# A two-layer hybrid-attention and expert-choice step: another order of the weight loads, a seventeenth slot, and a router that turns the raw rows

### What does this kernel compute?

```python
def trunk_layer(x, cond, p, lam_init, pos, ctx):
    mod = (jax.nn.silu(cond) @ p['w_ada'] + p['b_ada']).reshape(-1, 1, 6 * D_MODEL)
    shift1, scale1, gate1, shift2, scale2, gate2 = jnp.split(mod, 6, axis=-1)
    h = rmsnorm(x, p['norm1']) * (1.0 + scale1) + shift1
    y, own = attention_branches(h, p, lam_init, pos, ctx)   # MLA, GQA and differential attention, gated, @ w_out
    x = x + gate1 * y
    h = rmsnorm(x, p['norm2']) * (1.0 + scale2) + shift2
    x = x + gate2 * expert_choice_ffn(h, p)
    return x, own

def expert_choice_ffn(h, p):
    b, t, d = h.shape
    n = b * t
    cap = CAPACITY_FACTOR * n // N_EXPERTS
    xs = h.reshape(n, d)
    aff = jax.nn.softmax((xs @ p['w_router']).astype(jnp.float32), axis=-1)
    gate, idx = lax.top_k(aff.T, cap)
    xe = xs[idx]
    hg = jnp.einsum('ecd,edf->ecf', xe, p['w_gate'])
    hu = jnp.einsum('ecd,edf->ecf', xe, p['w_up'])
    ye = jnp.einsum('ecf,efd->ecd', jax.nn.silu(hg) * hu, p['w_down']) * gate[..., None].astype(h.dtype)
    out = jnp.zeros_like(xs).at[idx.reshape(-1)].add(ye.reshape(-1, d))
    return out.reshape(b, t, d)
```

### Which lines change?

- The order of the loads is another one. In layer 0 the slots of `gain2` and of `ada 0` are the first twelve, and the second loads of the first eight of these slots follow at once, ahead of the five slots that open during and after `out`. In layer 1 all 17 slots are filled in turn. The pairs are the same ones, in the order in which their slots come free.
- The second gate's rows are kept in 512 columns at 33536: the 96 partitions that use them hold the half row of their own stream and half. Four broadcast loads of 96 x 2 KB in all take the place of one of 1 MB. Slot 16 takes loads like the other slots.
- In layer 0 TensorE computes `gain2` and the first four blocks of `ada 0` ahead of `out`, and the last four behind the router's matmuls and among the gathers. In layer 1 `gain2` lies around the third transpose.
- The transposes ahead of the router take the residual rows as they are, not the normed ones. The scale goes into the router's weights (`WA`), the shift into a row of 16 logits for each stream (`WB`, from ten small matmuls), and the row's norm is applied to the logits. The copies out of PSUM are plain copies of 128 x 512.
- Five of the eight gathers for the sample, and in layer 1 six, stand ahead of the last position transposes; before, all stood behind them.

The diff, cut to its core:

```diff
@@ -215,17 +215,15 @@
         ahead = [(layer, ("gain2", u)) for u in range(4)]
         if layer + 1 < DEPTH:
             ahead += [(layer + 1, ("ada", 0, k)) for k in range(KC)]
-        alone = ahead.pop(0)
         experts = [("expert", n) for n in range(ALL_EXP)]
-        singly = [8, 9, 10] + at[0:2] + [15, 11] + at[2:4] + [12, 13] + at[4:8] + [14]
-        for n, slot in enumerate(2 * singly):
+        sooner, later, last_open = [8, 9, 10, 16] + at[0:2] + [15, 11], at[2:4] + [12, 13], at[4:8] + [14]
+        turn = sooner + later + last_open if layer + 1 == DEPTH else sooner + last_open + later
+        for slot in (sooner + later if layer + 1 < DEPTH else turn) + turn:
             of, unit = ahead.pop(0) if ahead else (layer, experts.pop(0))
             put(of, [unit], [slot])
-            if n == 2:
-                put(alone[0], [alone[1]], [16])
-        pairs = [sorted(at[n:n + 2]) for n in range(0, 8, 2)]
-        assert all(b == a + 1 for a, b in pairs)
-        turn = [[9, 10], pairs[0], [11], pairs[1], [12], [13, 8], pairs[2], pairs[3], [15, 14]]
+        pairs = [sorted(at[n:n + 2]) for n in range(0, 8, 2)] + [[9, 10], [13, 8], [15, 14]]
+        assert all(b == a + 1 for a, b in pairs[:4])
+        turn = sorted(pairs + [[11], [12], [16]], key=lambda group: max(turn.index(slot) for slot in group))
         n = 0
         while experts:
...
-        G2 = at(24032, 2, D)
+        G2 = at(33536, BF)
...
+        WA = at(o, 2, KC, NE)
+        WB = at(o + 668, 2, NE)
+        WB2 = at(o + 700, NE)[0:2]
...
+        rows_out, gain_out, g1_in, g2_in = sem("rows_out", 32), sem("gain_out", 64), sem("g1_in", 16), sem("g2_in", 64)
+        x1_half, x1_ok, silu_ok = sem("x1_half", NT), sem("x1_ok", NT), sem("silu_ok", NE)
+        shift_mm, shift_ok = sem("shift_mm", 2), sem("shift_ok", 2)
...
-            return PS[:, (4, 5, 6, 7, 1, 3, 4, 5)[c] if g == 0 else 6 + c % 2]
+            return PS[:, (5, 6, 7, 3, 1, 4, 5, 6)[c] if g == 0 else 6 + c % 2]
...
-        def h2_pieces(n):
-
-            t = LATE[n]
-            for c in range(KC):
-                yield c, min(t, 1), P * t, P * t + P, PS[:, 2 * n + c // 4, P * (c % 4):P * (c % 4) + P]
-
-        def h2_dve_chunk(c):
-            return c >= 4
...
                         .then_inc(gain_out.s, 16)
                 pool.wait_ge(gain_out.s, gain_out.at(l, 64))
-                pool.wait_ge(sqd_mm.s, sqd_mm.at(l, 1))
-                pool.dma_start(G2.rearrange("p s n -> p (s n)"), rows[l, 1].to_broadcast([P, 2 * D])).then_inc(g2_in.s, 16)
+                for h in range(2):
+                    for s, lo, hi in ((1, 0, CAP_S), (0, CAP_S, CAP)):
+                        row = rows[l, 1][:, D * s + BF * h:D * s + BF * h + BF]
+                        pool.dma_start(G2[64 * h + lo:64 * h + hi], row.to_broadcast([hi - lo, BF])).then_inc(g2_in.s, 16)
                 assert links[0] == POOL_LINKS, ("POOL_LINKS", links[0])
 
...
 
                 act.wait_ge(h2_mm.s, h2_mm.at(l, n + 1))
-                for c, s, lo, hi, ps in h2_pieces(n):
-                    if not h2_dve_chunk(c):
-                        ins = nc.scalar.activation(H2[:, c], ps, ACT.Identity, scale=AA[:, 1, s, c:c + 1],
-                                                   bias=MODC[:, s, 24 + c:25 + c])
-                ins.then_inc(h2_act.s, 1)
+                nc.scalar.copy(H2[:, 0:4].rearrange("p c n -> p (c n)"), PS[:, 2 * min(n, 1)]).then_inc(h2_act.s, 1)
 
...
                     act.wait_ge(x1_ok.s, x1_ok.at(l, n + 1))
                     nc.scalar.activation(XN2[:, t], X[:, t], ACT.Square, accum_out=ST[:, t:t + 1])\
                         .then_inc(ss_t.s, 1)
+                    h2_out(l, n)
                     act.wait_ge(ms_t.s, ms_t.at(l, n + 1))
                     nc.scalar.activation(RS[:, t:t + 1], RS[:, t:t + 1], ACT.Sqrt).then_inc(root_t.s, 1)
                     if n >= 1:
-                        nc.scalar.activation(WARM, AA[:, 1, 0, 0:1], ACT.Exp, scale=0.0)
-                    h2_out(l, n)
-                    if n >= 1:
+                        nc.scalar.activation(WARM[:, n:n + 1], AA[:, 1, 0, 0:1], ACT.Exp, scale=0.0)
                         act.wait_ge(logit_ok.s, logit_ok.at(l, n))
                         of = LG[:, STREAMS[n - 1][0]:STREAMS[n - 1][-1] + 1]
                         nc.scalar.activation(of, of, ACT.Exp).then_inc(aexp_ok.s, 1)
                     if n == 1:
-                        nc.scalar.activation(WARM, AA[:, 1, 0, 0:1], ACT.Sqrt, scale=0.0)
-
-                nc.scalar.activation(WARM, AA[:, 1, 0, 0:1], ACT.Sigmoid, scale=0.0)
+                        nc.scalar.activation(WARM[:, 0:1], AA[:, 1, 0, 0:1], ACT.Sqrt, scale=0.0)
...
-                        ins = nc.vector.tensor_scalar(H2[:, c], ps, AA[:, 1, s, c:c + 1],
-                                                      MODC[:, s, 24 + c:25 + c], ALU.mult, ALU.add)
-                ins.then_inc(h2_dve.s, 1)
+                nc.vector.tensor_copy(H2[:, 4:8].rearrange("p c n -> p (c n)"), PS[:, 2 * min(n, 1) + 1]).then_inc(h2_dve.s, 1)
...
+                    dve.wait_ge(aa_ok.s, aa_ok.at(l, 1))
+                    for s in range(2):
+                        nc.vector.tensor_tensor(WA[:, s], WR, AA[:, 1, s].rearrange("p (k o) -> p k o", o=1)
+                                                .to_broadcast([P, KC, NE]), ALU.mult)
 
...
                 nc.vector.scalar_tensor_tensor(out=OT2, in0=OT2, scalar=SUB, in1=RSD, op0=ALU.mult,
                                                op1=ALU.mult).then_inc(ot2_ok.s, 1)
+                dve.wait_ge(shift_mm.s, shift_mm.at(l, 1))
+                nc.vector.tensor_copy(WB2, PS[0:2, 4, 0:NE]).then_inc(shift_ok.s, 1)
                 for c in range(KC):
                     branch(l, ("br2", c))
-
+                    if c == 0:
+                        dve.wait_ge(shift_mm.s, shift_mm.at(l, 2))
+                        nc.vector.tensor_copy(WB, PS[:, 4, 32:32 + 2 * NE].rearrange("p (s e) -> p s e", s=2))\
+                            .then_inc(shift_ok.s, 1)
+
+                def gain_rows():
+
+                    dve.wait_ge(gain_mm.s, gain_mm.at(l, 1))
+                    nc.vector.tensor_tensor(ROW0[:, 0:256], PS[:, 5 if ahead else 4, 0:256], BR[:, BF:BF + 256], ALU.add)\
+                        .then_inc(gain_row.s, 1)
+
+                ahead = l + 1 < DEPTH
                 dve.wait_ge(g1_in.s, g1_in.at(l, 16))
                 nc.vector.memset(AFT, 1.0)
+                if ahead:
+                    gain_rows()
                 def residual(i):
 
                     t = LATE[i]
@@ -1253,9 +1258,13 @@
                                                        op1=ALU.mult).then_inc(user_dve.s, 1)
                         dve.wait_ge(user_dve.s, user_dve.at(l, evacuated(n)))
                         ins = nc.vector.tensor_tensor(x, x, TMP[:, h], ALU.add)
+                        ins.then_inc((x1_half, x1_ok)[h].s, 1)
                         if (i, h) == (1, 0):
                             h2_out(l, 0)
-                    ins.then_inc(x1_ok.s, 1)
+                    if i == 2:
+                        positions_out(0)
+                        dispatch_part(0, 1, 2).then_inc(early_ok.s, 1)
+                        h2_out(l, 2)
 
...
+                    ps = PS[:, 0, 0:nt * NE].rearrange("p (t e) -> p t e", t=nt)
                     lg, st, rs = LG[:, t0:t0 + nt], ST[:, t0:t0 + nt], RS[:, t0:t0 + nt]
-                    link(nc.vector.reduce_max(st, ps, AX), l)
+                    for n in range(nt):
+                        ins = nc.vector.scalar_tensor_tensor(out=lg[:, n], in0=ps[:, n], scalar=rs[:, n:n + 1],
+                                                             in1=WB[:, 1 - i], op0=ALU.mult, op1=ALU.add)
+                    link(ins, l)
+                    link(nc.vector.reduce_max(st, lg, AX), l)
                     top = st.rearrange("p (t o) -> p t o", o=1).to_broadcast([P, nt, NE])
-                    nc.vector.tensor_tensor(lg, ps, top, ALU.subtract).then_inc(logit_ok.s, 1)
+                    nc.vector.tensor_tensor(lg, lg, top, ALU.subtract).then_inc(logit_ok.s, 1)
                     dve.wait_ge(aexp_ok.s, aexp_ok.at(l, i + 1))
...
                 positions(0)
                 residual(2)
-                positions_out(0)
-                dispatch_part(0, 1, 2).then_inc(early_ok.s, 1)
-                h2_out(l, 2)
-                dve.wait_ge(gain_mm.s, gain_mm.at(l, 1))
-                nc.vector.tensor_tensor(ROW0[:, 0:256], PS[:, 3, 0:256], BR[:, BF:BF + 256], ALU.add)\
-                    .then_inc(gain_row.s, 1)
+                if not ahead:
+                    gain_rows()
                 affinities(1)
...
                 if l + 1 < DEPTH:
                     first_cols(l + 1)
-                dve.wait_ge(g2_in.s, g2_in.at(l, 16))
+                dve.wait_ge(g2_in.s, g2_in.at(l, 64))
...
```

(130 more changed lines are left out.)

### Where does the old version spend its time?

The page is one execution under the profiler, slowest core; times in us unless marked ns, Lnnn a source line. Parts: engine busy times, 40 slices in busy tenths (PEclk is TensorE's granted clock), DMA queues, the critical chain, the costliest instruction groups (busy, mean ns, idle before and its releaser), DMA issues.

```text
span 1958.8 us, 19088 instructions
## 1 busy us (share of the span) xinstructions
PE 1793.8 (92%) x7788; PEld 875.7 (45%) x7788; DVE 546.6 (28%) x1151; ACT 324.2 (17%) x801; POOL 108.3 (6%) x175
## 2 busy tenths in 40 slices
PE   6999999999998988889899999999998989898877
PEld 3555556655532332323255555566554333232222
DVE  1233225333412221221132341343334222121112
ACT  2232223220310000100022321222122000000001
POOL 0221030000000000000001400300000000000000
PEclk9999999999999999999999999999998999999999
DMA  9236222153799999999960462313527999999997
GB/s 388 74 151 260 93 101 76 65 215 150 280 427 428 429 427 429 428 429 428 424 226 35 184 249 86 118 55 118 222 101 292 402 429 428 428 429 429 428 427 298
DMA packets 58598, 542.69 MB, mean 277 GB/s; under 512 B 6984, under 2 KB 7432, under 8 KB 14224
## 3 DMA queue, kind: packets, MB, share of 16 engines
q1 hardware_dynamic: 56944, 535.65, 66.5%
q0 software_dynamic: 1568, 5.84, 0.8%
HBM read 538.24 MB, written 3.21 MB: 276 GB/s over the span
## 4 chain that ended last, share of the span: by engine, by line
PE 72%; DMA 18%; DVE 3%; SPq 3%; ACT 2%; issue 1%; DVEq 0%
PE banks L1930 20%; DMA ring<-in_w_exp 14%; PE banks L1568 13%; PE banks L1552 12%; PE banks L1589 6%; PE banks L1841 4%; PE banks L1447 4%; DMA arena<-in_w_exp 3%; PE banks L2000 2%; SPq L588 2%; DMA ring<-in_w_att 2%; PE banks L1736 1%; PE banks L1683 1%; PE banks L1907 1%; PE banks L1794 1%
## 5 line engine op out<-in xcount | busy, mean ns | idle before, releaser
L1930 PE MATMUL banks<-ring,arena 128*64 128x512 f32 x1552 | 358.5, 603 | 35.7 <-DMA ring<-in_w_exp 24.1
L1930 PE MATMUL banks<-arena 128*64 128x512 f32 x1520 | 342.3, 594 | 26.1 <-DMA arena<-in_w_exp 15.5
L1568 PE MATMUL banks<-arena,ring 128*128 128x384 f32 x768 | 252.7, 487 | 0.0
L1552 PE MATMUL banks<-ring,arena 128*128 128x384 f32 (+1 forms) x768 | 246.1, 482 | 2.7 <-ACT arena L756 1.8
L1930 PEld LDWEIGHTS banks<-ring,arena 128*64 128x64 f32 x1552 | 107.6, 138 | 265.0 <-issue 194.4
L1930 PEld LDWEIGHTS banks<-arena 128*64 128x64 f32 x1520 | 106.2, 137 | 243.1 <-issue 196.4
L1552 PEld LDWEIGHTS banks<-ring,arena 128*128 128x128 f32 x768 | 146.5, 192 | 97.9 <-issue 5.5
L1568 PEld LDWEIGHTS banks<-arena,ring 128*128 128x128 f32 x768 | 145.1, 190 | 98.9 <-issue 1.5
L1385 DVE TENSOR_TENSOR arena<-banks,arena 32x512 f32<-32x512 f32 (+1 forms) x128 | 87.9, 687 | 273.3 <-PE banks L1930 271.9
L1447 PE MATMUL banks<-arena 128*128 128x128 f32 (+3 forms) x740 | 107.0, 278 | 44.8 <-DVE arena L1370 18.6
L1447 PEld LDWEIGHTS banks<-arena 128*128 128x128 f32 (+3 forms) x740 | 82.4, 139 | 110.2 <-issue 48.3
(11 more groups left out here) (187 smaller groups left out, 1207.5 us busy)
## 6 DMA issues: line engine op xcount, KB each, us to landing
ring<-in_w_exp SPq DMA_DIRECT2D x78, 2048.0 KB, 29.0
arena<-in_w_exp SPq DMA_DIRECT2D x58, 2048.0 KB, 29.3
ring<-in_w_att SPq DMA_DIRECT2D x80, 1024.0 KB, 7.4
arena<-in_w_exp SPq DMA_DIRECT2D x74, 1024.0 KB, 26.7
ring<-in_w_exp SPq DMA_DIRECT2D x38, 1024.0 KB, 11.5
ring<-in_w_att SPq DMA_DIRECT2D x26, 768.0 KB, 9.1
arena<-in_w_att SPq DMA_DIRECT2D x12, 1024.0 KB, 8.9
ring<-in_w_att SPq DMA_DIRECT2D x8, 672.0 KB, 12.0
```

The costliest lines, as they stand in the source:

```text
L1552: ins = pe.matmul(ps[:, 0:width], hT[:, k, P * t:P * t + P], slots[n][:, c0:c0 + width], start=k == 0, stop=k == KC - 1)
L1568: ins = pe.matmul(ps[:, 0:TOK], w[:, k, P * (c % 2):P * (c % 2) + P], hT[:, k], start=k == 0, stop=k == KC - 1)
L1930: ins = pe.matmul(PS[64 * h:64 * h + 64, bank], lhs(k), slots[i][:, c0:c0 + BF], start=k == 0, stop=k == KC - 1)
```

### What were the times without the change?

| what | value |
|---|---|
| median of 3 runs | 1959.89 us (1958.48 to 1961.4) |
| the profiled execution | 1960.56 us, span 1958.8 us, mean granted TensorE clock 0.987 |
| TensorE matmul busy | 1793.8 us (92%) |
| VectorE / ScalarE / GpSimd busy | 546.6 / 324.2 / 108.3 us |
| chain that ended last | PE 72%, DMA 18%, DVE 3%, SPq 3%, ACT 2% |
| HBM read / written | 538.24 MB / 3.21 MB, 276 GB/s over the span |

### What was expected?

It took the experts of both layers as bound by the weight stream; -11 us in layer 0, -11 in layer 1 and +1 for the shift gave -21 us: 1939 us. The range, without numbers here, allowed half the gain and a still shorter chain.

### What happened to the run time?

The kernel needs nearly the same time, 0.47% less.

The changed kernel takes 1950.08 us (median of 5 runs, 1949.02 to 1952.78) against 1959.89 us. The ratio on record, which does not rest on the two medians alone (they give 0.9950), is 0.9953, with a 95% interval from 0.9938 to 0.9967. By the medians it is 9.8 us faster, less than half of the 21 us that were forecast. The profiled execution has a span of 1949.8 us (before 1958.8) and a mean granted clock of 0.986 (before 0.987).

The account below looks back on a forecast made before the run.

Parts of the forecast that it names:

- 11 us forecast for each layer: Layer 0: 5 MB loaded ahead, -11 us; layer 1: norm out of the chain, gathers moved, one more slot, together -11 us.
- The experts are bound by the weight stream: Experts of both layers: TensorE waits 19.9 us for loads in layer 0; at most about 20 us can be won per layer.
- Eight loads fill the hole from 480 to 500 us, and 17 full slots end the lead: Layer 0, before the output projection: eight loads (8.4 MB, 19.6 us) can use nearly idle DMA engines, until 17 slots are full.
- About 7 us of matmuls move ahead and delay the release of the projection's slots; 5 MB of lead, -11 us in layer 0: Layer 0: matmuls moved before the output projection delay its slots' release; 5 MB counted, smaller gate rows included: -11 us.
- The shorter router chain and the moved gathers give 8.9 us in layer 1: Layer 1, before the experts: norm leaves the chain, 2.6 us twice; the sample's gathers of 3.71 us move into waits.
- One more slot is one load, 2.4 us, in layer 1: Layer 1's experts: the additional slot holds one more load, worth 2.4 us of the -11 us there.
- The smaller gate rows: Layer 0's load queue: the second gate's smaller rows were included in the 5 MB counted for -11 us.
- The shift's matmuls cost 0.5 us a layer: Ahead of the attention's third branch: the shift's copy and matmuls cost 0.5 us a layer, +1 us.
- The way to the other side: Layer 0: eight blocks before the projection wait for loads not landed; with 7 us exposed matmuls and longer logits, 1967 us.

### Why the prediction had the direction right and the size wrong

The main cause of the outcome: in layer 0 the change lets weight loads fill 20 us in which the DMA engines stood nearly idle (6.24 MB moved from 480 to 500 us, against 0.07 MB), and the expert stream is 8.2 us shorter for it (449.3 to 441.1 us from the first expert matmul to the last load). But its experts begin 6.7 us later (70.1 to 76.8 us after the attention's third branch), and most of that delay is TensorE's clock. Matmuls of the second gate and the next modulation had stood in the router's chain; with most of them moved ahead of the projection TensorE stands in gaps while VectorE computes the prompt's residual, and its granted clock falls to between 0.50 and 0.61. With three unused matmuls put into TensorE's gaps there and ahead of the sample's second router matmuls, the clock stayed at 1.00, the experts began after 71.6 us, and the last load landed 512.5 us after the branch, against 517.8 and 516.6 us in two profiles without them. The whole kernel took 1949.09 us beside 1953.41 us, but the intervals of these two times overlap. Of the 11 us forecast for each layer, layer 0 gave 1.5 us up to its last landing and 1.3 us in the step to layer 1's first matmuls, and layer 1 gave 7.1.

- **The experts are bound by the weight stream.** Right. Both landings end the layers, and with the clock held the last landing of layer 0 moved by as much as the start did (5.3 and 5.2 us against the first profile of the changed kernel, 4.1 and 4.0 against the second).
- **Eight loads fill the hole from 480 to 500 us, and 17 full slots end the lead (what is loaded ahead of its use).** Right. The DMA engines went from 0 and 0.05 busy to 1.01 and 0.58. With four more loads brought forward as well, the stream from the first expert matmul took 440.9 us, no less; the queue stood at 0.00 from 536 to 544 us, and its next load waited 23.6 us for the experts' matmuls to free a slot. Putting the matmuls back behind the projection brought 449.4 us back.
- **About 7 us of matmuls move ahead and delay the release of the projection's slots; 5 MB of lead, -11 us in layer 0.** This step failed. The 5 MB came: 5.0 MB less were left to move when the experts began, 11.7 us at 428 GB/s (the forecast wrote 11). But the stream gave 8.2 us, as the DMA engines moved 348 GB/s in the first 30 us of the experts, where it had been 427: loads waited 23.4 us in all there for the experts' matmuls to free slots. And the forecast charged the moved matmuls to the slots only and let the experts begin when they did before. With full slots the end of the layer is the start of the experts plus 441 us, so each us of delay comes off, and the start moved by 6.7 us.
- **What the 6.7 us are.** The moved matmuls add 5.8 us between the branch and the projection (1.2 to 7.0 us). With the clock held the way from the projection's start to the experts is 4.3 us shorter than before (64.6 for 68.9 us), so that they cost about 1.5 us in the end, by one execution of each kernel. The other 5.2 us are the clock (4.0 us in the second profile of the changed kernel): between 524 and 536 us it stood at 0.50 to 0.61, and there the router's 16 matmuls for the prompt took 3.60 us where they took 1.96 at full clock, the first eight sample gathers 2.05 for 1.14, the next twelve 2.77 for 1.50, and the modulation's blocks 3.09 for 2.13. That is 4.8 us of TensorE's time, a part of which a wait for VectorE takes up at full clock. The first profile alone has an earlier fall as well, 0.83 from 510 to 520 us, in which four matmuls of the projection took 3.15 us for 1.96.
- **What TensorE did before the clock fell.** It was busy for 2.37 of 4 us, with two gaps of 0.96 and 0.67 us around eight transposes; with these gaps filled it was busy for 3.97 us, and the clock did not fall. A level of 0.50 is 1.2 of 2.4 GHz. The Trainium skill, page "TensorE: Matmul & The Clock Gate", section "What's actually happening", puts the clock down to a gate that activity releases; the filled gaps agree with that, since nothing but activity was added.
- **The shorter router chain and the moved gathers give 8.9 us in layer 1.** The mechanism was right in part and the size too large: 4.8 us (71.9 to 67.1). The forecast took the norm out of the chain twice, but in the kernel before it stood there only once, for the prompt. The sample's router ended 38.3 us after the projection's start before and 39.1 us now. Before, TensorE went straight from the projection's matmuls to it; now it waits for VectorE, which copies the transposed rows out of PSUM only after two steps of the norm (0.17 and 0.75 us in the chain). The prompt's router ended 2.8 us sooner. From there to the experts it was 14.1 us and is 12.1: of the 3.7 us of gathers 2.0 came back, net. The 3.7 us were a price at a low clock (0.60 from 1490 to 1500 us); the same 16 gathers took 1.98 us in layer 0 at full clock. In the changed kernel the clock is 0.79 from 1490 to 1500 us, and the prompt's first twelve gathers take 2.83 us where the first ten take 1.33 at full clock in layer 0.
- **One more slot is one load, 2.4 us, in layer 1.** The size agrees: the stream there is 2.3 us shorter in the changed kernel, and 3.0 us with only the slot, the smaller gate rows and the order of the loads changed. The slot by itself was not run.
- **The smaller gate rows**, counted within the 5 MB of layer 0. In the kernel before 0.8 MB of the rows' broadcast ran beside the experts' loads, and none does now. As time this does not show by itself: with only slot, rows and order changed, the last landing of layer 0 came 0.8 us sooner after the branch.
- **The shift's matmuls cost 0.5 us a layer.** Not seen: layer 1's attention took 422.0 us before and 421.8 after.
- **The way to the other side**, blocks that wait for loads that have not landed: it did not come about; these blocks ran at their usual pace, 3.59 and 3.43 us.

### What carries over to other kernels?

A matmul that looks free to move, since it stands in a wait of TensorE, may be part of what holds the clock through that wait; before it is moved, look at the granted clock of that stretch in windows of a few us, and price the chain behind it at half clock as well. A lead in a weight stream ends where the buffers are full. From there the end of the stage is the consumer's start plus a constant (441 us here, in four profiles of three kernels), so that work moved ahead of the consumer to free buffers costs what it adds there less what it takes out of the chain behind (5.8 less 4.3 us here, with the clock held). A slot more pays where loads wait for slots (2.3 to 3.0 us in layer 1, together with what was changed beside it), and little where the queue is busy already (0.8 us in layer 0).

### What was not expected of the hardware?

After two gaps of under 1 us each, with TensorE busy for 2.37 of 4 us, the granted clock stood at 0.50 to 0.61 for the next 12 us in one kernel, although TensorE was then busy without a gap, with the prompt's router matmuls, gathers and blocks of the modulation; with gaps that went on, it stood at 0.50 to 0.54 for 16 us in another kernel. In the kernel before TensorE was busy for 2.76 of 4 us in such a stretch (524 to 528 us), and the clock stayed at 1.00. In the second profile of the changed kernel it was busy for 3.19 of 4 us (520 to 524 us), and the clock fell to 0.82 and then to 0.50. What decides between a fall and none these runs do not show. Three matmuls of 2.7 us in all, put into the gaps, brought the last landing of layer 0 4.1 us forward against the changed kernel run beside it, in one profile of each.
